# Paged attention in a decoder step: four heads' scores side by side, the prompt's attention placed inside the cache's groups

**Profiler page.** The page is one execution under the profiler, slowest core; times in us unless marked ns, Lnnn a source line. Parts: engine busy times, 40 slices in busy tenths (PEclk is TensorE's granted clock), DMA queues, the critical chain, the costliest instruction groups (busy, mean ns, idle before and its releaser), DMA issues. The chain is left out here.

```text
span 2158.5 us, 32756 instructions
## 1 busy us (share of the span) xinstructions
PE 1803.2 (84%) x12297; PEld 1043.4 (48%) x12298; DVE 705.2 (33%) x1785; ACT 305.6 (14%) x639; POOL 364.2 (17%) x469
## 2 busy tenths in 40 slices
PE   6998977688888987775999998988488889987775
PEld 4555644344445543442556555544344455544442
DVE  1111237312233332216302444443611423331226
ACT  0221211000111110100122222221110111110010
POOL 3000100222222222210001012110022222222210
PEclk8999988799999999988798799997699999999997
DMA  9488965699999999959324389981699999999976
GB/s 348 147 314 307 366 231 234 259 424 416 387 383 403 418 411 393 408 229 333 105 70 162 103 275 284 294 279 66 270 402 422 415 399 404 422 408 407 403 290 219
DMA packets 133127, 675.12 MB, mean 313 GB/s; under 512 B 28432, under 2 KB 41360, under 8 KB 92709
## 3 DMA queue, kind: packets, MB, share of 16 engines
q1 hardware_dynamic: 84880, 570.20, 66.9%
q10 hardware_dynamic: 22180, 56.23, 7.7%
q0 software_dynamic: 25968, 47.32, 6.1%
HBM read 651.29 MB, written 47.99 MB: 324 GB/s over the span
## 5 line engine op out<-in xcount | busy, mean ns | idle before, releaser
L2292 PE MATMUL bank<-ring,work 128*64 128x256 f32 x4096 | 536.7, 421 | 143.3 <-DMA ring<-in_exp_w 140.0
L2292 PEld LDWEIGHTS bank<-ring,work 128*64 128x64 f32 x4096 | 340.5, 152 | 308.8 <-issue 130.2
L2020 PE MATMUL bank<-ring,uT 128*128 128x512 f32 (+1 forms) x896 | 256.7, 503 | 1.9 <-ACT work L1002 0.9
L2304 PE MATMUL bank<-ring,work 128*64 128x512 f32 x1032 | 249.9, 605 | 1.3 <-DVE work L1741 1.0
L788 POOL DMA_INDIRECT work<-u_d,work x128 | 130.6, 1020 | 640.5 <-DVE work L1707 334.8
L1707 DVE COPY work<-work 128x1 int32<-128x1 int32 (+1 forms) x128 | 19.3, 153 | 530.5 <-ACT work L1161 529.7
L2020 PEld LDWEIGHTS bank<-ring,uT 128*128 128x128 f32 (+1 forms) x896 | 119.4, 169 | 131.3 <-issue 115.7
L795 POOL DMA_INDIRECT pair_d<-work x128 | 132.6, 1036 | 267.6 <-DVE work L1711 250.1
L1161 ACT ACTIVATE work<-bank 128x128 f32<-128x128 f32 x128 | 35.5, 277 | 674.1 <-PE bank L2292 674.1
L1157 ACT COPY work<-bank 128x512 f32<-128x512 f32 x128 | 74.9, 585 | 292.7 <-PE bank L2304 292.7
L2284 PE MATMUL bank<-ident,work 128*128 128x128 f32 x516 | 97.5, 312 | 21.6 <-DMA work<-u_d,work 21.6
(11 more groups left out here) (357 smaller groups left out, 1721.6 us busy)
## 6 DMA issues: line engine op xcount, KB each, us to landing
ring<-in_exp_w SPq DMA_DIRECT2D x128, 2048.0 KB, 17.9
ring<-in_exp_w SPq DMA_DIRECT2D x128, 1024.0 KB, 13.0
ring<-in_ada_w SPq DMA_DIRECT2D x24, 2048.0 KB, 10.9
ring<-in_cache_k SPq DMA_DIRECT2D x128, 256.0 KB, 4.2
ring<-in_cache_v SPq DMA_DIRECT2D x128, 256.0 KB, 5.5
ring<-in_gla_w_in SPq DMA_DIRECT2D x6, 2048.0 KB, 17.2
ring<-in_kv_w_mod SPq DMA_DIRECT2D x4, 2048.0 KB, 11.4
work<-pair_d ACTq DMA_DIRECT2D x4, 2048.0 KB, 9.6
```

The source lines that it names most:

```text
L2020: ins = mm(out, uT[:, c, t0:t0 + r], ring_pair(unit)[:, c, cols], start=(c == 0), stop=(c == KT - 1), skip_group_check=(t == ST))
L2292: ins = mm(psum[s][64 * c:64 * c + 64, 0:2 * P].rearrange("p (a n) -> p a n", a=2), xT[:, s, j * P + 64 * half:j * P + 64 * half + 64], gu ...
L2304: ins = mm(psum[3 + s][64 * c:64 * c + 64, :], hT[:, s, 64 * f:64 * f + 64], w[:, f, c * 512:(c + 1) * 512], start=(f == 0), stop=(f == 1) ...
```

**Old kernel.**

- Median of three runs: 2154.64 us
- The profiled execution, its own time: 2159.98 us
- Its span: 2158.5 us
- TensorE matmul, weight load: 1803.2 us (84%), 1043.4 us (48%)
- VectorE, ScalarE, GpSimd busy: 705.2, 305.6, 364.2 us
- DMA: 675.12 MB, mean 313 GB/s
- Mean granted TensorE clock: 0.902 of full speed

**Task.**

```
s = einsum('bqhd,bkhd->bhqk', q, k) * hd ** -0.5
s = s + fq - fk                        # sums of log forget gates of the query's and the key's row
p = softmax(where(causal, s, -inf))
out = einsum('bhqk,bkhd->bqhd', p, v)  # 8 heads of 128; then out @ w_o, residual, layer norm, experts
```

**Modification.**

- **Keys.** Whole key pages (128 rows of 4 KB) are loaded once per sample into units 4 to 7 and serve both groups of that sample. Each page has its own semaphore and is freed by itself, when the second group has turned it. Values are loaded as before, in halves, into units 0 to 3.
- **Scores by pages.** TensorE turns one page's four heads at a time (even pages copied by ScalarE, odd ones by VectorE, four buffers), and makes the scores of that page for four heads with four matmuls of 128 columns on the four column groups of the array.
- **Prompt steps in the groups.** Step g of the prompt's 16 runs inside group g. The forget sums of all heads are spread over the partitions by eight matmuls during the query projection and kept as tables in `u`, mask included, in place of the second score matmul. The division moves ahead of the transpose: the probabilities are multiplied by a diagonal of reciprocals. The value product is made transposed, so it lands in `uT` directly.
- **Outputs turned on chip.** The samples' outputs are transposed by TensorE and copied to `uT` by VectorE; the DRAM tensor `og_d`, its stores and loads and the stage `fox_o` go. `fox_w_o` is laid out by heads on the host.
- **Scores in halves.** The bias additions and the maximum are done for 512 cached columns at a time.
- **Hand-over.** The six products of the output projection are placed among the last group's steps; `load_modulation` and `load_norm` are issued earlier, and the first expert's units depend on the last values, not on the projection.
- The loops over samples are written out.

The core of the diff, in the order of the file: SP's loads, POOL's fetches, ScalarE's group, VectorE's group and its end, then TensorE's tables (in the query projection), turns, scores, group and end.

```diff
-            def load_pages(g, b, s, first):
+            def load_pages(b, first=False):
...
+                for j in range(PAGES):
+                    if not first:
+                        sp.wait_ge(kt_full, b * 16 + (j - 7))
+                    elif j % 4 == 0:
+                        free_units(("fox_k", j // 4))
+                    sp.dma_start(key_page(j), W["cache_k"][ds(page[j], 1)].rearrange("o r h d -> (o r) (h d)"))\
+                      .then_inc(sem(f"k_landed{j}"), 16)
+                for half in range(2):
...
+                        sp.wait_ge(fo_full, b * 2 + (half - 1))
...
             with pool.Fori(1, DB) as b:
                 for s in range(2):
-                    put(b * 2 + (s - 1), b - 1, s)
-                    fetch(b, s)
+                    pool.wait_ge(sem("sc_ready"), b * 2 + (s - 1))
+                    fetch_bias(b, s)
+                    pool.wait_ge(fo_full, b * 2 + (s - 1))
+                    fetch_values(b, s)
...
+            for g in range(GROUPS):
+                keys_turned(g, 0)
+                keys_turned(g, 2)
+                if g:
+                    exponents(g - 1)
+                keys_turned(g, 4)
+                prompt_exponents(g)
+                if g:
+                    probs_turned(g - 1)
+                keys_turned(g, 6)
+                prompt_turned(g)
+                prompt_out(g)
...
+            for g in range(GROUPS):
+                keys_turned(g, 1)
+                prompt_softmax(g)
+                if g >= 2:
+                    out_turned(g - 2)
+                keys_turned(g, 3)
+                if g:
+                    new_probs_turned(g - 1)
+                keys_turned(g, 5)
+                prompt_norm(g)
+                old_scores(g)
+                keys_turned(g, 7)
+                if g:
+                    group_out(g - 1)
+                if g + 1 < GROUPS:
+                    prepare(g + 1)
+                new_scores(g)
+            out_turned(GROUPS - 2)
+            new_probs_turned(GROUPS - 1)
+            group_out(GROUPS - 1)
+            out_turned(GROUPS - 1)
             residual(2, "fox_wo", 4)
...
+                if h == 2:
...
+                    for n in range(4):
+                        for i in range(2):
+                            ins = mm(psum[(2, 6, 3, 4)[n]][:, i * SEQ:(i + 1) * SEQ], selneg[:, 2 * n + i, :],
+                                     fT[:, 0:SEQ], start=True, stop=True)
...
+            def turn_keys(g, j):
+                b, s = divmod(g, 2)
+                if s == 0:
+                    pe.wait_ge(sem(f"k_landed{j}"), 16 * (b + 1))
+                if 4 * g + j // 2:
+                    pe.wait_ge(sem(("kt_act", "kt_dve")[j % 2]), 4 * g + j // 2)
+                for i in range(4):
+                    ins = pe.transpose(psum[j % 2][:, i * P:(i + 1) * P],
+                                       key_page(j)[:, (4 * s + i) * P:(4 * s + i + 1) * P], ident[:, :])
+                ins.then_inc(kt_full, 1)
...
+            def page_scores(g, j):
...
+                for i in range(4):
+                    ins = mm(psum[2 + j // 4][32 * i:32 * i + 32, (j % 4) * P:(j % 4 + 1) * P], qz[:, s, i, :],
+                             kt_sb[:, j % 4, i * P:(i + 1) * P], start=True, stop=True, tile_position=(0, 32 * i),
+                             skip_group_check=True)
+                ins.then_inc(sem("s_full"), 1)
...
+            for g in range(GROUPS):
+                turn_keys(g, 0)
+                turn_keys(g, 1)
+                prompt_scores(g)
+                turn_keys(g, 2)
+                if g >= 2:
+                    turn_out(g - 2)
+                page_scores(g, 0)
+                turn_keys(g, 3)
+                page_scores(g, 1)
+                turn_keys(g, 4)
+                page_scores(g, 2)
+                new_scores(g)
+                if g:
+                    turn_probs(g - 1)
+                turn_keys(g, 5)
+                page_scores(g, 3)
+                prompt_turn(g)
+                turn_keys(g, 6)
+                page_scores(g, 4)
+                turn_keys(g, 7)
+                page_scores(g, 5)
+                if g:
+                    values(g - 1)
+                prompt_values(g)
+                page_scores(g, 6)
+                page_scores(g, 7)
+            turn_out(GROUPS - 2)
...
+            product(("fox_wo", 0, 0), 0, units[0])
+            turn_probs(GROUPS - 1)
...
+            product(("fox_wo", 1, 0), 0, units[1])
+            values(GROUPS - 1)
+            product(("fox_wo", 0, 1), 1, units[0])
+            turn_out(GROUPS - 1)
+            product(("fox_wo", 1, 1), 1, units[1])
+            wait(pe, "og_done", GROUPS)
+            for j in range(2):
+                product(("fox_wo", j, 2), 2, units[j])
```

More of the change, by code:

```diff
@@ L501, in plan @@
             wr.at(0)
[L502 to L506, removed]
+            for half in range(2):
+                wr.take(("fox_v", half), 2, (fo_full, GROUPS - 1 + half), loads=0)
+            for half in range(2):
+                wr.take(("fox_k", half), 2, (kt_full, 8 * GROUPS - 4 + 4 * half), loads=0)
+            wr.at(4)
             for j in range(2):
@@ new lines, in exponents @@
+            def exponents(g):
+                wait(act, "max_ready", g + 1)
+                act.activation(sc, sc, ACT.Exp, bias=stat[:, 16:17], accum_out=stat[:, 18 + g % 2:19 + g % 2])\
+                   .then_inc(signal("exp_ready"), 1)
+            def probs_turned(g):
+                for half in range(2):
+                    wait(act, "pt_full", 3 * g + half + 1)
+                    act.copy(pT[:, 4 * half:4 * half + 4, :].rearrange("p a b -> p (a b)"), psum[5 - half][:, :])\
+                       .then_inc(signal("pt_act"), 1)
@@ L1904, in _ @@
-            for m in range(2 * FH - 3, 2 * FH):
-                p_out(m)
+            turn.wait_full(dve, ("fox", 2, 1))
+            own_mask = causal[:, :].unsqueeze(1).to_broadcast([P, 2, P])
+            for n in range(4):
+                heads = slice(2 * n, 2 * n + 2)
+                bias = psum[(2, 6, 3, 4)[n]][:, :].rearrange("p (h n) -> p h n", h=2)
+                wait(dve, "table_full", n + 1)
+                run.do(dve.tensor_copy(seen_bias[:, heads, 0:P], bias[:, :, 0:P]))
+                run.do(tt(seen_bias[:, heads, P:SEQ], bias[:, :, P:SEQ], own_mask, ALU.add))
+                run.do(tt(own_bias[:, heads, :], bias[:, :, 0:P], own_mask, ALU.add))
@@ L1973, in _ @@
-            run.base, run.n = start + (DB - 3) * 2 * per, 0
-            for s in range(2):
-                fox_group(2 * DB - 2 + s, DB - 1, s, (DB - 2 + s) * 16, last=(s == 1))
-            probs_turned(2 * DB - 1)
-            dve.wait_ge(sem("og_stored1"), 16 * (DB - 1))
-            group_out(2 * DB - 1, 1)
-            wait(dve, "o_prompt_done", 2 * FH)
-            for _ in range(2):
-                dve.nop().then_inc(sem("u_ready"), 1)
-            dve.wait_ge(sem("og_loaded"), 16 * DB)
@@ L2569, in _, with turn_out @@
-            fox_group(0, 0, 0, 0, first=True)
-            fox_group(1, 1, 0, 0)
-            with pe.Fori(1, DB) as b:
-                for s in range(2):
-                    fox_group(b * 2 + s, s, b, b + (s - 1))
-            turn_probs(2 * DB - 1)
-            values(2 * DB - 1, 1, DB - 1)
-            turn_stage("fox_o")
-            projection("fox_wo")
+            def turn_out(g):
+                wait(pe, "og_ready", g + 1)
+                pe.wait_ge(sem("sc_ready"), min(g + 2, GROUPS))
+                pe.transpose(psum[7][:, 384:512], og[:, g % 2, :], ident[:, :]).then_inc(signal("ogT_full"), 1)
@@ new lines, in _ @@
+            turn_out(GROUPS - 2)
+            units = [weights_landed(pe, ("fox_wo", j)) for j in range(1)]
+            wait(pe, "o_prompt_done", GROUPS)
+            product(("fox_wo", 0, 0), 0, units[0])
+            turn_probs(GROUPS - 1)
+            units.append(weights_landed(pe, ("fox_wo", 1)))
+            product(("fox_wo", 1, 0), 0, units[1])
[3 more added lines that the diff above has]
+            product(("fox_wo", 1, 1), 1, units[1])
```

429 lines of the change are left out of this document (191 added, 238 removed).

**Outcome.** The kernel now needs 2.5% less time.

The changed kernel takes 2097.5 us (median of four runs, 2094.25 to 2103.28) against 2153.9 for the kernel before on the same chip: a ratio of 0.975, 95% interval 0.9728 to 0.9771. So it is faster, as forecast, but by some 56 us and not by 79. The profiled execution took 2094.25 us, its span is 2092.7.

The account below looks back on a forecast made before the run. Time saved ahead of the DMA-bound expert stage (0.96 busy) counts fully; TensorE sets the groups at 13.9 us, DMA next. Prompt stage -38.3, groups -29.3, hand-over -11.7: -79.3 us, to 2075 us; 8 in 10 from 2052 to 2112.

Parts of the forecast that it names:

- The range: Whole kernel: 8 in 10 from 2052 us, a little under the DMA floor, to 2112.
- rival 1: Cache groups: DMA engines become the bound at their present 282 GB/s, period 15.3 us, kernel 2096 us; 15 in 100.
- rival 2: Groups: TensorE's clock falls; 2256 us at 1.2 GHz, 8 in 100 slower; milder 2085 to 2145, 10 in 100.
- The prompt stage: Prompt's attention ahead of the groups: its 43.1 us disappear, query projection gains 4.8; net -38.3 us.
- The tables: Query projection: eight 256-column matmuls spreading the forget sums, 0.60 each, add 4.8 us on TensorE's path.
- TensorE's work: One cache group: 12.4 us of work plus 1.5 of waits for VectorE, a period of 13.9 us.
- rival 3: Page scores in the groups: four heads don't run side by side, period 19 us, kernel 2152; 4 in 100.
- the prompt's steps: Prompt matmuls placed in each group: 0.41 us per 128 columns, 0.60 per 256; mean 1.75 us a group.
- The supply of keys: Key page loads in the groups: pages freed one by one land before needed, hidden with some 3 us to spare.
- The hand-over: Last scores to third tile's input, output products between the last group's steps: 54.7 us against 66.4, -11.7.
- the groups: Sixteen cache groups: first 11 us, fifteen of 13.9; 219.5 us against 248.8, -29.3.
- the DMA floor: Loads of one group: the DMA engines need at least 12.6 us, software queue included, under the 13.9 period.

Follow-up runs that it names:

- e6: Changed kernel with the next page numbers read between the value halves and, from the second batch, only 256 of 512 value columns loaded: 2073.2 us, ratio 0.964.
- e4: Changed kernel with SP reading the eight page numbers of a batch twice: 2133.4 us, ratio 0.99 to the kernel before.
- e1: Changed kernel with SP's batch loop written out and the next batch's page numbers read between the value halves: 2086.0 us, ratio 0.9679 to before.
- e11: The changed kernel itself measured again, on another chip: 2098.8 us, ratio 0.9747 to the kernel before.
- e3: Changed kernel loading, from the second batch on, only 256 of the 512 columns of each value page: 2102.6 us, ratio 0.9756 to before.
- e12: Changed kernel, page numbers read ahead, value half 1 split: four pages before the next batch's keys, four behind them: 2083.4 us, ratio 0.9658.
- e5: Changed kernel, page numbers read ahead, a batch's eight keys loaded before value half 1 of the batch before: 2080.3 us, ratio 0.9673.
- e9: Changed kernel, page numbers read ahead, six keys loaded first, then the previous batch's value half 1, then the last two keys: 2089.5 us, ratio 0.9734.
- e2: Changed kernel with only SP's loop over batches written out, page numbers read where they were: 2089.4 us, ratio 0.9706 to before.
- e7: Changed kernel with the sixteen prompt steps left out on every engine: 2100.5 us, ratio 0.9753 to the kernel before.
- e8: Changed kernel with key pages freed four at a time instead of one by one: 2097.3 us, ratio 0.9744 to the kernel before.

**Why the prediction was right in sign and 22 us off.**

**The range held by luck.** 2097.5 lies above the 2055 to 2089 that the forecast gave 60 in 100 to. It is inside the range to 2112 since that took in rival 1, whose cause did not come, and the milder half of rival 2, which came only in part.

**The prompt stage: right in sum, by two errors.** -37.6 for -38.3. The tables took 3.7 us to the next matmul (1138.07 to 1141.74) where 4.8 had been added. The rest of the 5.5 lies behind them: the first two heads take 10.78 us, and 10.73 in the trace of before, but the six others take 27.7 for 25.9. From 1142 to 1146 us TensorE was granted 0.62, without a gap in its work, where before's projection was granted 1.00 from 1132 to 1162. The forecast had no such term.

**TensorE's work: right in kind, 0.9 a group too high.** 13.0 in e6 for the forecast 13.9. Four heads' scores took 0.24 us (1174.99 to 1175.23), as forecast: they do run side by side, so rival 3 falls. A page with its transposes and both changes of form took 0.94 (1174.05 to 1174.99) for a forecast 0.88, so the pages are not where the 0.9 lies. Some 0.3 of it are waits: the prompt's transposes waited 0.82 for VectorE, forecast 1.1. Another 0.3 is the prompt's steps: the matmuls of a second half-block took 1.62 in the group from 1238.37 (0.43, 0.55 and 0.64 us to the next start), where 0.60 and four times 0.41, 2.24, were taken. The 0.60 had been read as the length of a row; to the next start it was 0.53. The rest is pages that follow one another without a change of form.

**The supply of keys: the step that failed.** It was put as "hidden, with some 3 us to spare" and "SP's queue issues 24 loads a batch instead of 32, and each key load waits behind the one before only in the order in which pages are used". It reckoned the time of transfers, and not SP's own time ahead of key page 0: the eight value issues (4.0) were put at the start of the transfer alone, and the reading of page numbers (4.6, with the loop's turn 5.65) was left out. The second group of the batch began at 1238.37, and TensorE turns page 0 first in it, so that room was free by 1239 or so. Page 0 was to land some 9 us into that group; the load into its room went out only 9.0 us into it, at 1247.33. With this the supply takes 30.06 a batch; TensorE's 27.8 was taken for the longer. e4 makes SP's own time 4.5 us longer, and the period grows by 5.8; e1 takes it away, and the period falls until the DMA engines end the gain.

**The hand-over: right.** 54.3 for 54.7. Of the miss, 12.2 us are the groups and 2.0 the later start. The remaining 9 are no step: the sum was taken off the median, and the two profiled executions differ by 9 us more than the medians. e11's trace, 0.8 us above its median, has 233.9 us for the groups and 56.4 for the hand-over, so the groups are the term that missed there too.

**Rival 1 gives the measured time, 2096, but not by its cause.** Its sign, TensorE waiting for key pages, was there. The share of 0.90 was not its sign alone, since the forecast had 0.9 for itself too. e3 shows that fewer bytes don't help the changed kernel. Where it was right is in the size: the DMA floor was forecast as 12.6 a group, 25.2 a batch, and is 27.1 a batch by e12. The packets of e12's trace from 1218.78 to 1355.79 us tell where the 1.9 lies. A row of 4 KB took 0.187 us, forecast 0.177, so a batch's keys take 12.0 for 11.3. Its values take 13.4 for 13.1. All the rest, the software queue above all, takes 1.8 where 0.8 had been allowed. Once the gap is gone this floor, some 27 us against TensorE's 26, ends the gain.

**Rival 2, the clock, came only in part.** The groups were granted 0.96, with dips after waits for keys. What the forecast made of the rule of the Trainium skill ("TensorE: Matmul & The Clock Gate", Part 4: transposes don't count as busy like matmuls), a clock at its lower level in the groups, did not come: in e5 the transposes of keys, probabilities and outputs took 79.3 of TensorE's 154.5 busy us from 1222 to 1400 us, and the stretch was granted 1.00. What a stretch of transposes alone would be granted no run here shows.

**What to carry to other kernels.**

Count an in-order queue's own time between the event that frees a buffer and the load that refills it: the issues ahead of it, register reads, the loop's turn. A DMA share of 0.9 doesn't prove that the DMA engines are the bound; cut the bytes and see whether the time follows. When a wait must be somewhere, put it where it is short and the queue behind it stays full: e5's at the values is 1.2 us a batch, and its period is 1.6 above e6's, which has no such wait; e9's at the keys took the clock and the DMA engines' work with it.

**What was not expected of the hardware.**

- Reading a page number into a register of SP costs 0.57 us (e4 against the changed kernel), and the turn of a loop with such reads about 1 us (e2).
- With work taken from TensorE its clock was lower: without the prompt steps the stretch was granted 0.84 instead of 0.96, with 27.8 us of key waits in the stage instead of 17.6. Over the whole program all four executions of e7 were granted 0.898 to 0.903, those of the changed kernel 0.911 to 0.916. How much of it is due to the missing steps and how much to longer waits wasn't told apart.
- The clock fell behind the table matmuls, though TensorE worked without a gap: behind 3.7 us of matmuls that use 8 of the array's 128 rows it was in part at the lower of its two levels, 1.2 GHz (granted 0.62 from 1142 to 1146 us). It is so in the other runs too: the six heads behind the tables take 27.5 to 29.2 us in e1, e2, e5, e6, e7, e8, e11 and e12, and 25.9 before, while the two heads ahead of them take 10.3 to 10.8 in all of them. The prompt stage of before, granted 0.50 with gapless records, had such matmuls too (L2473). That they are the cause is argued, not shown; no run leaves them out.
